# Moving the middle w_down loads of a mixture-of-experts block from SyncE's DMA queue to ScalarE's

## The diff under test

The two rows of w_down of experts 1 to 29 are issued by ScalarE, in its own queue, inside its step: after the copy of `sel` and before the copy of `y`, once `dn_used` shows the whole down projection in front as complete. SyncE keeps w_gate_up in plain order, and as before the loads of the first two experts, w_down of 30 and 31 and what follows. `HALF_LATE` and `LATE_GU` go. The same bytes go to the same slots.

```diff
-HALF_LATE, LATE_GU = 12, 18
@@
+        def down_row(e, uu, first):
+            src = w_down[e, uu] if isinstance(e, int) else w_down[bass.ds(e, 1), uu].rearrange("o p n -> (o p) n")
+            return src, ring[:, first + DN_ROW * uu:first + DN_ROW * (uu + 1), :].rearrange("p s n -> p (s n)")
@@ sync
             def load_down_row(e, uu, first, landed):
-                src = w_down[e, uu] if isinstance(e, int) else w_down[bass.ds(e, 1), uu].rearrange("o p n -> (o p) n")
-                dst = ring[:, first + DN_ROW * uu:first + DN_ROW * (uu + 1), :].rearrange("p s n -> p (s n)")
+                src, dst = down_row(e, uu, first)
                 sp.dma_start(dst, src).then_inc(landed, 16)
@@ sync
-            def next_down(e):
-                for uu in range(4 // DN_ROW):
-                    sp.wait_ge(dn_used, (e - 1) * 4 + DN_ROW * (uu + 1))
-                    load_down_row(e, uu, 16, s_dn[uu])
-            next_gu(2, 0)
-            next_gu(3, 1)
-            next_down(1)
-            with sp.Fori(2, HALF_LATE // 2) as it:
+            with sp.Fori(1, E // 2) as it:
                 for h in range(2):
                     next_gu(2 * it + h, h)
-                    next_down(2 * it + h - 2)
-            for e in range(HALF_LATE, LATE_GU):
-                next_gu(e, e % 2, range(0, 2))
-                next_down(e - 2)
-                next_gu(e, e % 2, range(2, 4))
-
-            for e in range(LATE_GU, E):
-                next_down(e - 2)
-                next_gu(e, e % 2)
@@ scalar
+            def next_down(e):
+                act.wait_ge(dn_used, e * 4)
+                for uu in range(4 // DN_ROW):
+                    src, dst = down_row(e, uu, 16)
+                    act.dma_start(dst, src).then_inc(s_dn[uu], 16)
+
-            def act_step(e, proj=False):
+            def act_step(e, proj=False, down=True):
                 sigmoid_glu(e - 1)
                 evac_gu(e)
                 if proj:
                     evac_proj(0)
                 evac_gathered(e + 1)
                 evac_sel(e - 1)
+                if down:
+                    next_down(e)
                 evac_y(e - 1)
                 if proj:
                     evac_proj(1)
@@ scalar
             for e in range(PROJ_STEP, E - 1):
-                act_step(e, proj=e == PROJ_STEP)
+                act_step(e, proj=e == PROJ_STEP, down=e < E - 2)
```

## The program it belongs to

```python
def moe_ffn(hf, router_w, router_b, w_gate_up, b_gate_up, w_down, b_down):
    logits = hf @ router_w + router_b
    top_vals, top_idx = lax.top_k(logits, 4)           # 32 experts
    gates = softmax(top_vals)
    # for each expert e, for the tokens xb that chose it, with their gate weights wt:
    gu = xb @ w_gate_up[e] + b_gate_up[e]              # 1024 x 2048, f32: 8.39 MB
    glu_in = minimum(gu[:, 0::2], 7.0)
    lin = clip(gu[:, 1::2], -7.0, 7.0)
    hid = (lin + 1) * (glu_in * sigmoid(1.702 * glu_in))
    y = hid @ w_down[e] + b_down[e]                    # 1024 x 1024, f32: 4.19 MB
    # summed into the tokens as y * wt
```

## The kernel as it stood

| what | before |
|---|---|
| median of 3 runs | 1135.35 us (1133.72 to 1135.76) |
| the profiled execution's own time | 1134.38 us |
| its span | 1132.6 us |
| TensorE matmul busy | 1056.3 us (93%) |
| ScalarE busy | 214.4 us (19%) |
| moved by DMA over the span | 440.97 MB, mean 389 GB/s |
| chain that ended last, share of the span | PE 52%, DMA 42% (`ring<-in_w_down` 37%, `ring<-in_w_gate_up` 4%) |
| TensorE's idle ahead of down matmuls, put down to `in_w_down` | 25.6 us |
| TensorE's idle ahead of gate-up matmuls, put down to `in_w_gate_up` | 16.3 us |

### Its profile

How to read it: one execution, slowest core, us unless ns; L and a number is a source line. 1 busy time by engine, 2 the same in 40 slices (tenths; PEclk the granted TensorE clock), 3 DMA queues, 4 the chain that set the end, 5 groups by cost and what they waited for, 6 DMA issues and landing times.

```text
span 1132.6 us, 13415 instructions
## 1 busy us (share of the span) xinstructions
PE 1056.3 (93%) x5386; PEld 479.4 (42%) x5386; DVE 366.7 (32%) x618; ACT 214.4 (19%) x324; POOL 21.9 (2%) x34
## 2 busy tenths in 40 slices
PE   7999998999999999999999999999999999999875
PEld 6999973333333333333333333333333333233344
DVE  5547755222332222233322233222222222122255
ACT  5346622111111101111111111111111110111027
POOL 1230000000000000000000000000000000000000
PEclk9999998999999999999999999999999999999998
DMA  8675789999999999999999999999999999999960
GB/s 307 228 300 190 295 364 362 376 428 427 430 427 429 429 429 428 428 430 427 429 429 429 428 428 430 427 429 429 429 427 429 430 426 429 427 428 428 424 266 38
DMA packets 38427, 440.97 MB, mean 389 GB/s; under 512 B 4416, under 2 KB 7360, under 8 KB 8704
## 3 DMA queue, kind: packets, MB, share of 16 engines
q1 hardware_dynamic: 37824, 438.86, 92.4%
q10 hardware_dynamic: 576, 1.72, 0.4%
HBM read 437.95 MB, written 2.62 MB: 389 GB/s over the span
## 4 chain that ended last, share of the span: by engine, by line
PE 52%; DMA 42%; DVE 4%; ACT 1%; issue 1%; SPq 0%; DVEq 0%; ACTq 0%
PE ps L694 49%; DMA ring<-in_w_down 37%; DMA ring<-in_w_gate_up 4%; PE ps L934 1%; PE ps L891 1%; DMA ring<-in_w_o_pool 1%; DVE ring_split L1079 1%; DMA ring<-in_w_in 1%; ACT ring_split L476 1%; DVE ring_split L1378 0%; PE ps L898 0%; PE ps L790 0%; DVE acc L1410 0%; DVE ring L1409 0%; PE ps L823 0%
## 5 line engine op out<-in xcount | busy, mean ns | idle before, releaser
L694 PE MATMUL ps<-ring,xg 128*64 128x512 f32 x2048 | 452.2, 596 | 17.1 <-DMA ring<-in_w_gate_up 16.3
L694 PEld LDWEIGHTS ps<-ring,xg 128*64 128x64 f32 x2048 | 143.0, 137 | 321.8 <-issue 287.4
L694 PE MATMUL ps<-ring,mid 128*64 128x512 f32 x1024 | 230.6, 597 | 27.1 <-DMA ring<-in_w_down 25.6
L1267 DVE TENSOR_TENSOR xg<-ps,consts 128x512 f32<-128x512 f32 x32 | 22.1, 691 | 643.3 <-PE ps L891 643.3
L694 PEld LDWEIGHTS ps<-ring,mid 128*64 128x64 f32 x1024 | 70.0, 137 | 165.6 <-issue 121.8
L582 ACT ACTIVATE gu_sb<-ps 128x1024 f32<-128x1024 f32 x32 | 32.8, 1024 | 468.7 <-PE ps L694 468.7
L1297 DVE TENSOR_TENSOR acc<-acc,ps 128x1024 f32<-128x1024 f32 x64 | 75.0, 1212 | 0.0
L694 PE MATMUL ps<-acc_split,ring_split 128*128 128x256 f32 x384 | 70.3, 284 | 1.8 <-DVE ring L1092 1.8
L694 PE MATMUL ps<-y_sb,sel 64*128 64x512 f32 x256 | 63.6, 615 | 0.7 <-ACT y_sb L592 0.7
L592 ACT ACTIVATE y_sb<-ps 128x512 f32<-128x512 f32 x32 | 19.1, 598 | 237.7 <-PE ps L694 237.7
L694 PE MATMUL ps<-hfn,pick 128*64 128x512 f32 x256 | 62.2, 607 | 0.8 <-DVE pick L1254 0.8
(11 more groups left out here) (169 smaller groups left out, 631.4 us busy)
## 6 DMA issues: line engine op xcount, KB each, us to landing
ring<-in_w_gate_up SPq DMA_DIRECT2D x120, 2048.0 KB, 29.2
ring<-in_w_down SPq DMA_DIRECT2D x60, 2048.0 KB, 24.8
ring<-in_w_gate_up SPq DMA_DIRECT2D x16, 1024.0 KB, 10.1
ring<-in_w_in SPq DMA_DIRECT2D x15, 1024.0 KB, 5.4
ring<-in_w_down SPq DMA_DIRECT2D x8, 1024.0 KB, 27.7
ring<-in_w_out SPq DMA_DIRECT2D x4, 1024.0 KB, 4.8
ring<-in_w_ple_gate SPq DMA_DIRECT2D x4, 1024.0 KB, 35.4
ring<-in_w_o_pool SPq DMA_DIRECT2D x2, 1024.0 KB, 7.4
```

Of the source, the lines that this page charges most:

```text
L694: return pe.matmul(o, l, r, start=start, stop=stop, **kw)
L1267: tt(xg[:, h, :, :].rearrange("p (a c) s -> p a c s", a=2), bank(6).rearrange("p (c a s) -> p a c s", c=4, a=2), consts[:, C_FFN:C_FFN + K ...
```

## Forecast, written ahead of the run

Bound, where the change acts, by weight bytes: 29.3 us an expert at 429 GB/s. With 0.5 to 1 us near 225 us and the other effects absorbed, the sum was 0 to 1 us longer: 1136 us, range 1131 to 1143 us.

## Measured

The edit cost 0.53% of the run time.

| what | before | after |
|---|---|---|
| median | 1135.55 us (1133.72 to 1137.70, 6 runs) | 1140.95 us (1138.34 to 1144.44, 6 runs) |
| ratio, 95% interval | | 1.0053 (1.0039 to 1.0066) |
| the profiled execution's own time, its span | 1134.38 us, 1132.6 us | 1139.83 us, 1137.9 us |
| the chain that ended last | PE 52%, DMA 42% | PE 58%, DMA 32% |

The change made the kernel 0.53% slower, about 5.4 us. The prediction's range held the time, but its likeliest case, no change, did not happen.

The account below looks back on a forecast made before the run.

Parts of the forecast that it names:

- its likeliest case, no change: Whole kernel: time within 0.2% of before, chance 0.56, against 0.16 for faster and 0.28 for slower.
- No byte is taken away, the stream stays full at 429 GB/s: Middle stretch: the same bytes, 12.58 MB an expert in 29.3 us at 429 GB/s, DMA engines without free time.
- The rival that the prediction priced: Full stream of 845 us: alternating queues lower the rate to 424 GB/s, 10 us more, 1145 us; slower overall had 0.28.
- its opposite: Full stream: one queue fills the other's packet gaps, rate rises slightly, share 1.01 leaves little; faster overall had 0.16.
- 0.5 to 1 us near 225 us, where row 0 goes out later: Early expert, stream not yet full (share 0.91): row 0 of w_down issued 3.76 us later costs 0.5 to 1 us.
- The two issues delay ScalarE's copy of y, and TensorE's waits for DMA absorb that: ScalarE's copy of y, starting at 617.72 us before: delayed by about 1 us, absorbed by TensorE's waits for DMA.
- An early w_down only lets w_gate_up land later by as much: From 230 us on: SyncE always has w_gate_up rows outstanding, so early w_down only delays w_gate_up's landing by as much.
- The bytes ahead of the row that lands at 1074.3 us are the same, so the end is: Stream's end: the same bytes precede expert 30's w_down row, where the chain leaves the stream and compute alone follows.
- w_down takes 19.6 us at even shares: From about 617.7 us: w_down's 4.19 MB land by about 637 us, about when the next down projection wants them.

## Review

### Why the prediction was half right: the stream did not change, its end no longer set the time

The measured outcome is 1140.95 against 1135.55 us, 0.53% slower (0.39 to 0.66%). That the prediction's range of 1131 to 1143 us held this was its width: its sum gave 0 to 1 us, and nothing in it led to 5 us. The main cause: in two queues w_down and w_gate_up share the stream, and the rows no longer land in the order in which TensorE needs them. TensorE runs behind the stream, and when the stream ends, as late as before, it has 5 us more left to do. Moving only w_down of experts 20 to 29 to ScalarE's queue gave the whole loss (1140.08 us), and leaving only these ten with SyncE took it away (1134.95 us), both against 1134.39 us of the kernel before in the same series.

- **"No byte is taken away, the stream stays full at 429 GB/s": right.** After the change the middle runs at 428 GB/s with a share of 1.01, and 1000 to 1094 us at 424 GB/s where it was 423. The rival that the prediction priced, two queues that lower the rate for 10 us more, did not happen, and neither did its opposite. The Trainium skill, "Trainium Kernel Development and Optimization", section Key Constraints, says that DMAs issued from several engines run on the same 16 DMA engines and interleave, so that a second issuer only saves issue time. The trace agrees: the second queue raised the rate nowhere.
- **"0.5 to 1 us near 225 us, where row 0 goes out later": too much.** The window from 200 to 230 us moved 376 GB/s against 377. Row 0 went out 3.45 us later (228.31 against 224.86 us; the 3.76 us of the prediction include the second issue itself), and rows of w_gate_up were in flight.
- **"The two issues delay ScalarE's copy of y, and TensorE's waits for DMA absorb that": right to within about 2 us.** TensorE's idle ahead of the scatter grew from 0.7 to 10.7 us over the kernel. With the copy of y put first it fell back to 0.7 us, TensorE waited 9 us more for weights, and the kernel still took 1139.71 us; the interval of that run leaves at least 3.2 us of the loss.
- **"An early w_down only lets w_gate_up land later by as much": this step failed.** The bytes are as many, but their order is not the order of need. For the gate-up of expert 27 the last row of w_gate_up landed at 953.9 us instead of 946.9 us, because w_down of 26 was taking its share: its first row landed at 950.8 us, 10 us ahead of its use. TensorE waited 2.87 us for the row of w_gate_up and started the next gate-up 8.5 us later than before (972.23 against 963.73 us). The kernel before lands its rows there in the order of use, since from expert 18 on it asks for w_down ahead of the next w_gate_up; the change gave that order up together with the single queue, and the prediction gave this no term. From expert 19 on TensorE ran 6 to 8.5 us later than in the kernel before. A row of w_down now takes a median of 15.4 us from issue to landing (24.8 before), one of w_gate_up 45.0 us (29.2 before). As long as the stream goes on, the lag can still be made up, as TensorE's step of 26.4 us is shorter than the bytes' 29.3 us, and waits only move. The prediction stopped there.
- **"The bytes ahead of the row that lands at 1074.3 us are the same, so the end is": the first half held, the conclusion did not.** It took for granted that TensorE would still be waiting at that row. Three differences add up: TensorE started the gate-up of 30 at 1033.05 us against 1026.79 us (6.3 us late); its step then took 28.67 us against 26.44 us, as w_down of 29, issued at 1029.9 us and sharing the stream, landed at 1054.6 us and made it wait 2.01 us (2.2 us more), while the first row of w_gate_up of 31, used only from 1061.7 us, had landed at 1047.7 us; from the gate-up of 31 to the down projection of 31 it took 26.30 us against 29.68 us, as it no longer waited for the stream's last rows (3.4 us less). 6.3 + 2.2 - 3.4 = 5.1 us, which is the difference at the start of the last down projection (1088.02 against 1082.91 us).
- **"w_down takes 19.6 us at even shares": close, a little short.** On the chain of waits w_down took about 22.9 us from issue to landing, 183 GB/s or 43% of the stream's 429. The Trainium skill, "DMA: Bandwidth & Descriptors", section Queues, rings and completion order, says that each engine goes round robin between the queues in which it has work. The landing times fit with turns of a little under half each; no run shows the turns themselves.

That the order of landing costs time without a second queue showed in a kernel with SyncE's queue alone and the requests in plain order (w_gate_up of e, then w_down of e-2). There w_down of 29 landed behind w_gate_up of 31, at 1065 us, 33.35 us of TensorE's work remained from it to the last down projection, and the kernel took 1149.88 us, 15 us more than before, with the stream still at 424 to 429 GB/s. That a second queue need not cost anything showed with the last ten left to SyncE: 19 of the 29 experts still loaded w_down through ScalarE's queue, and the loss was gone. That the cause in the changed kernel is the sharing, and not earlier requests for w_gate_up, showed when w_gate_up was asked for from expert 18 on only after the down projection three experts back, as in the kernel before, but w_down stayed with ScalarE: 1140.54 us, with a wait of 2.96 us for the last rows of w_gate_up of 26.

Two things stay open. Row 0 of w_down used to be asked for at half of the down projection in front, row 1 at its end; leaving the last ten to SyncE restored this too, and no run took it apart from the queue. And how few of the last experts would be enough to bring the loss was not tried; with ten of them left to SyncE, TensorE had caught up within two steps.

### What to carry to other kernels

In a kernel bound by one stream of weights, the number of bytes and the rate fix the time only up to the last landed byte; the rest is what the compute engine has left to do then. So beside "is the stream still full" ask in what order the bytes land against the order in which they are used, and read it from the last load on the chain of waits: if this is no longer the stream's last needed row, the compute has fallen behind. The second queue added no bandwidth to this full stream (428 against 429 GB/s); it gave up the single order. Near the end of the stream that is what cost, while earlier in it the disorder could be made up, here by steps of 26.4 us of compute against 29.3 us of bytes: 4.8 us in two steps. One queue alone is no cure: its requests must be in the order of use too.

### What the runs showed of the hardware

TensorE's granted clock fell after some of the longer waits. In the changed kernel it waited 4.10 us for w_gate_up ahead of 602 us, and the windows around are (stretch, its us, busy us of PE, PEld, DVE, ACT, POOL, PEclk, DMA share, GB/s):

```profile
598.00:602.00 4.00, 0.07 (x2) 0.00 (x0) 0.00 (x0) 0.00 (x0) 0.00 (x0) 1.00 1.00 426
602.00:605.00 3.00, 2.84 (x10) 0.97 (x12) 0.00 (x0) 0.00 (x0) 0.00 (x0) 0.72 1.00 426
605.00:612.00 7.00, 7.00 (x30) 2.18 (x28) 0.00 (x0) 1.90 (x3) 0.00 (x0) 0.87 1.01 431
...
612.00:640.00 28.00, 27.62 (x132) 9.74 (x128) 7.00 (x12) 3.12 (x5) 0.00 (x0) 1.00 1.00 428
```

So it ran part of 602 to 612 us at the lower of its two levels (1.2 and 2.4 GHz). The kernel before, whose waits in the middle are at most 1.40 us, was granted 1.00 from 230 to 1080 us. Sixteen matmuls behind the wait of 2.87 us that ended at 953.94 us took 5.35 us instead of 3.65 us; behind a wait of 2.88 us that ended at 895.22 us they took 3.65 us. The loss does not need it: with only the last ten in ScalarE's queue the matmuls of expert 27, behind a wait of 2.94 us, took 3.65 us, the granted clock was 1.00 from 890 us to the end of the stream, and that kernel lost as much.
